# An encoder block with 64 experts: gate and up in plain fp32 on two column tiles, three expert slots

## The chip, the cores and the metric

One core of one Trainium2 chip runs the whole kernel. The metric is device microseconds of an execution: 1450.84 us, median of 3 runs (1450.58 to 1451.16), before the change. All data are fp32.

## The reference

The input is x, 512 tokens of 1024 values. A token mixer comes first, then a mixture of experts, then a last norm:

```python
h = rmsnorm(x, g_mix)
u, v, cb, cc, xc, ga, gb = split(h @ w_in)          # 1024 -> 7 x 1024
y_a = spatial_gate(gelu(u), gelu(v), w_s, b_s, g_sgu)   # chunks of 128 tokens
y_b = cb * short_conv(cc * xc, w_conv)              # 3 taps
x = x + (sigmoid(ga) * y_a + sigmoid(gb) * y_b) @ w_out
h2 = rmsnorm(x, g_ffn)
# router: best of 8 groups, then the best 2 of its 8 experts, with weights
for e in range(64):                                  # only the rows routed to e
    y[rows_e] = (silu(h2[rows_e] @ w_gate[e]) * (h2[rows_e] @ w_up[e])) @ w_down[e]
x = rmsnorm(x + weight0 * y0 + weight1 * y1, g_final)
```

w_gate[e] and w_up[e] are 1024 x 512, w_down[e] is 512 x 1024: 2.10 MB each, 6.29 MB an expert, 403 MB in all. The 512 tokens give 1024 assignments, 16 an expert on average.

## The kernel before

**First stage.** Eight chunks j of 128 columns, each with seven projections (`project`, `mix_act`, `mix_dve`); their weights are split into a rounded fp32r part (hi) and a remainder (lo), so that three fast fp32r matmuls stand for one fp32 matmul. Then `out_proj`, the norm, the store of h2 to DRAM (h2_rows), router logits and routing for four tiles t of 128 tokens, interleaved by hand (lines 623 to 642 on TensorE). The scratch of this stage (h_hi, h_lo, m_hi, m_lo, in_hi) lies in the tiles that the experts' weights use later.

**Tables.** For each expert a column of up to 64 (CAP) token numbers is made (tok_tab, id_tab). If an expert had more rows, the whole loop over experts would run again (`passes`); here it runs once.

**Experts.** Each expert n takes a slot s = n mod 2 of gu_raw (gate in 2s, up in 2s + 1) and dn_raw. For each:

- GpSimd gathers its rows of h2 from DRAM into xg[s] (`gather`, line 431).
- TensorE transposes them into bank 6 (`transpose_rows`, line 651); ScalarE copies them out as hi (`x_hi`, line 831), VectorE takes the remainder (`x_lo`, line 1133). Hi and lo stand side by side as 128 columns of xs.
- Weights are split in 8 units of 128 x 1024: ScalarE rounds to w_hi (`hi_unit`, line 826), VectorE subtracts (`lo_unit`, line 1128). A ring of 4 units lies between them and TensorE.
- `product` (line 662) multiplies xs with w_hi and w_lo of each unit. Rows 0 to 63 of the result are the hi rows' product, rows 64 to 127 the lo rows'; lines 851, 1146 and 867, 1152 add them (g_sum, u_sum). Gate has bank s, up has bank 2 + s.
- Silu on ScalarE (line 860), gate times up on VectorE (line 1156), four transposes (line 674), their copy (line 837).
- `down` (line 686) is plain fp32: the left half of the columns goes to partitions 0 to 63 of bank 4, the right half to partitions 64 to 127 of bank 5. Lines 843 and 1139 copy the halves to ye[s].
- GpSimd scatters ye[s] to y_rows in DRAM (`scatter`, line 436).

The order on each engine is written out. TensorE works on gate and up of expert n with the transposes and down of expert n - 1 between them:

```python
product(n, s, 0, s)
transpose_rows(i_next, 1 - s); hid_transposes(n - 1)
product(n, s, 1, 2 + s)
down(n - 1, i_prev, 1 - s)
```

**Loads.** All weight loads are issued by SP, in order, each behind the semaphore that frees its place. Expert 0 is loaded in the first stage. Up and down of expert 1 go out after `out_proj`, gate of expert 1 only once the first gather has landed:

```python
sp.wait_ge(gathered[0], 16)
load_gate_up(1, 1, 0)
```

After that `load_next_gate_up` waits until the lo units of gate (of up) of expert n - 2 are made (lo_done), and `load_next_down` until its down product is done (down_done). g_final is loaded when the last expert's units are made (line 366). After the last scatter y_rows come back (line 371), and `combine` and `finish` write the output.

## Time and profile before

| | |
|---|---|
| median of 3 runs | 1450.84 us (1450.58 to 1451.16) |
| profiled execution | 1451.17 us, span 1449.5 us |
| TensorE busy | 1259.7 us, 87% of the span |
| VectorE busy | 1056.8 us, 73% |
| ScalarE busy | 843.2 us, 58% |
| GpSimd busy | 376.4 us, 26% |
| mean granted TensorE clock | 0.967 |
| DMA | 459.82 MB, 317 GB/s on average |

The span goes from the first to the last instruction of the one profiled execution; the execution's own time has 1.7 us more around it. The granted clock is a share of 2.4 GHz: 1.00 is 2.4 GHz, 0.50 is 1.2 GHz. PE is TensorE, PEld its weight loads, DVE VectorE, ACT ScalarE, POOL GpSimd, SP SyncE; a q behind a name is that engine's sequencer. Matmuls overlap and their ends are modelled, so a busy PE is not one at its peak.

### The profile page before, as it was taken

How to read it: one execution, taken by the hardware profiler on the slowest of the kernel's cores; microseconds unless marked ns; L12 is line 12 of the kernel's file. 1: busy time of each engine (PE TensorE's matmuls, PEld its weight loads, DVE VectorE, ACT ScalarE, POOL GpSimd, SP SyncE). 2: the span in 40 equal slices, each digit the busy share in tenths (PEclk: the TensorE clock that was granted, in tenths of full speed). 3: DMA queues.
4: the chain of work that ended last, by engine and by line, in shares of the span. 5: the costliest groups of instructions: out<-in, count | busy, mean ns of one | idle time of the engine just before them, and what ended most of it. 6: DMA issues, size and time to landing. Idle time of an engine off the chain costs nothing.

```text
span 1449.5 us, 19191 instructions
## 1 busy us (share of the span) xinstructions
PE 1259.7 (87%) x5606; PEld 798.2 (55%) x5606; DVE 1056.8 (73%) x1369; ACT 843.2 (58%) x1073; POOL 376.4 (26%) x290
## 2 busy tenths in 40 slices
PE   7999999999759988888888888888889888888880
PEld 6888888888646444444444544444444544444440
DVE  5755555554769888777777887887887887788774
ACT  6333322332268677676667766776776776676651
POOL 0000000000035423323333343333233234334321
PEclk9999999999879999999999999999999999999995
DMA  8532323333369999999999999999999999999954
GB/s 288 216 99 87 101 87 94 95 103 129 144 221 393 412 409 418 411 405 409 405 408 415 415 411 420 413 416 416 405 412 413 403 413 408 406 401 416 407 193 175
DMA packets 73809, 459.82 MB, mean 317 GB/s; under 512 B 11200, under 2 KB 11200, under 8 KB 57280
## 3 DMA queue, kind: packets, MB, share of 16 engines
q1 hardware_dynamic: 68512, 451.23, 78.8%
q0 software_dynamic: 5280, 8.40, 1.7%
q8 instruction: 7, 0.11, 0.0%
q14 instruction: 10, 0.08, 0.0%
HBM read 453.63 MB, written 10.81 MB: 320 GB/s over the span
## 4 chain that ended last, share of the span: by engine, by line
DMA 53%; PE 27%; DVE 8%; issue 6%; ACT 4%; POOL 1%; SPq 0%; DVEq 0%; ACTq 0%; POOLq 0%
DMA gu_raw<-in_w_gate 52%; PE bank L513 14%; PE y_ps L513 6%; DVE w_lo_r L1128 5%; PE bank L585 3%; ACT w_hi L826 2%; PE bank L662 2%; ACT arena L860 1%; PE y_ps L686 1%; PE bank L530 0%; PE bank L607 0%; DMA gu_raw<-in_xT 0%; DVE resid L1205 0%; DMA gu_raw<-y_rows 0%; POOL rst L497 0%
## 5 line engine op out<-in xcount | busy, mean ns | idle before, releaser
L1128 DVE TENSOR_TENSOR w_lo_r<-gu_raw,w_hi 128x1024 fp32r<-128x1024 f32 x512 | 597.3, 1216 | 191.3 <-ACT w_hi L826 191.2
L826 ACT ACTIVATE w_hi<-gu_raw 128x1024 fp32r<-128x1024 f32 x512 | 505.6, 1046 | 281.4 <-DMA gu_raw<-in_w_gate 258.3
L662 PE MATMUL bank<-w_hi,xs 128*128 128x512 f32 x1024 | 459.2, 448 | 122.8 <-DVE w_lo_r L1128 120.6
L662 PE MATMUL bank<-w_lo_r,xs 128*128 128x512 f32 x1024 | 412.5, 403 | 0.0
L436 POOL DMA_INDIRECT y_rows<-arena,sca_idx x64 | 254.9, 3983 | 564.7 <-issue 503.5
L662 PEld LDWEIGHTS bank<-w_hi,xs 128*128 128x128 f32 x1024 | 197.1, 193 | 336.8 <-DVE w_lo_r L1128 185.9
L686 PE MATMUL y_ps<-dn_raw,b_sp 128*64 128x512 f32 x1024 | 233.8, 598 | 0.7 <-ACT b_sp L837 0.7
L662 PEld LDWEIGHTS bank<-w_lo_r,xs 128*128 128x128 f32 x1024 | 198.4, 194 | 26.6
L686 PEld LDWEIGHTS y_ps<-dn_raw,b_sp 128*64 128x64 f32 x1024 | 68.0, 136 | 133.3 <-issue 132.4
L513 PE MATMUL bank<-dn_raw_r,arena_r 128*128 128x512 f32 x320 | 125.4, 392 | 0.0
L513 PE MATMUL bank<-dn_raw_r,w_hi 128*128 128x512 f32 x256 | 102.2, 399 | 9.3 <-DVE gu_raw_r L909 9.3
L513 PE MATMUL bank<-gu_raw_r,w_hi 128*128 128x512 f32 x256 | 100.4, 392 | 0.0
L735 ACT ACTIVATE w_hi<-arena 128x1024 fp32r<-128x1024 f32 x36 | 37.8, 1055 | 84.0 <-DMA arena<-in_w_in 72.9
L431 POOL DMA_INDIRECT arena<-h_rows,gat_idx x64 | 64.0, 1000 | 75.2 <-issue 71.5
L406 POOL TENSOR_TENSOR lnr<-lnv,mhalf 128x4 f32<-128x4 f32 x8 | 8.1, 1009 | 272.2 <-DVE lnv L958 272.2
L513 PEld LDWEIGHTS bank<-dn_raw_r,arena_r 128*128 128x128 f32 x320 | 60.5, 189 | 12.9
L513 PEld LDWEIGHTS bank<-dn_raw_r,w_hi 128*128 128x128 f32 x256 | 48.6, 190 | 18.9 <-issue 9.3
L651 PEld LDWEIGHTS bank<-ident,arena 64*128 64x128 f32 x512 | 37.0, 140 | 34.0 <-issue 34.0
L651 PE MATMUL bank<-ident,arena 64*128 64x64 f32 x512 | 45.8, 230 | 10.9 <-DMA arena<-h_rows,gat_idx 10.9
L513 PEld LDWEIGHTS bank<-gu_raw_r,w_hi 128*128 128x128 f32 x256 | 48.7, 190 | 9.6
L513 PE MATMUL y_ps<-dn_raw_r,w_lo_r 128*128 128x512 f32 x128 | 50.0, 390 | 0.0
L513 PE MATMUL y_ps<-dn_raw_r,arena_r 128*128 128x512 f32 x128 | 49.8, 389 | 0.0
(174 smaller groups left out, 1281.2 us busy)
## 6 DMA issues: line engine op xcount, KB each, us to landing
gu_raw<-in_w_gate SPq DMA_DIRECT2D x64, 2048.0 KB, 25.1
gu_raw<-in_w_up SPq DMA_DIRECT2D x64, 2048.0 KB, 24.5
dn_raw<-in_w_down SPq DMA_DIRECT2D x128, 1024.0 KB, 23.0
arena<-in_w_in SPq DMA_DIRECT2D x56, 512.0 KB, 3.6
gu_raw<-y_rows SPq DMA_DIRECT2D x4, 1024.0 KB, 7.9
arena<-in_w_out SPq DMA_DIRECT2D x7, 512.0 KB, 3.2
gu_raw<-in_xT SPq DMA_DIRECT2D x4, 512.0 KB, 6.9
resid<-in_x SPq DMA_DIRECT2D x1, 2048.0 KB, 7.6
```

The lines of the kernel that those rows point to most:

```text
L406: pool.tensor_tensor(lnr[:], lnv[:], mhalf[:], ALU.pow).then_inc(ln_rstd, 1)
L431: pool.indirect_dma_start(xg[s][0:rows, :], None, h2_dram, bass.IndirectOffsetOnAxis(ap=gat_idx[0:rows, s:s + 1], axis=0), bounds_check=T ...
L436: pool.indirect_dma_start(y_dram, bass.IndirectOffsetOnAxis(ap=sca_idx[0:rows, s:s + 1], axis=0), ye[s][0:rows, :], None, bounds_check=2 * ...
L513: last = pe.matmul(bank[k], w[k][:, c * P:(c + 1) * P], h[:, c, :], start=(c == 0 and w is in_hi and h is h_hi), stop=(c == NC - 1 and w i ...
L585: last = pe.matmul(bank[2 * (t % 2) + h], m, w[:, cols], start=(k == order[0] and i == 0), stop=(k == order[-1] and i == 2))
L651: last = pe.transpose(bank[6][:, c * CAP:(c + 1) * CAP], xg[s][:, c * P:(c + 1) * P], ident[0:CAP, 0:CAP])
L662: last = pe.matmul(bank[b], xs[:, s, u * UC + c, :], part[:, k % RING, c * FE:(c + 1) * FE], start=(u == 0 and c == 0 and part is w_hi), s ...
L686: last = pe.matmul(bank[4 + h][h * CAP:(h + 1) * CAP, :], hidT[:, c, :], dn_raw[:, s, c * D + h * HALF:c * D + (h + 1) * HALF], start=(c = ...
L735: act.activation(in_hi[k], in_raw[k], ACT.Copy).then_inc(in_hi_done, 1)
L826: act.activation(w_hi[:, k % RING, :], gu_raw[:, 2 * s + half, u * UC * FE:(u + 1) * UC * FE], ACT.Copy).then_inc(hi_done, 1)
L860: act.activation(g_act, g_sum, ACT.Silu).then_inc(g_act_ready, 1)
L1128: dve.tensor_tensor(w_lo[:, k % RING, :], gu_raw[:, 2 * s + half, u * UC * FE:(u + 1) * UC * FE], w_hi[:, k % RING, :].bitcast(F32), ALU.s ...
```

## The change

Gate and up no longer use hi and lo parts. The 64 rows of an expert, transposed, are the stationary operand of plain fp32 matmuls; gate's result goes to partitions 0 to 63 of bank b, up's to partitions 64 to 127 of the same bank (b = n mod 2). w_hi, w_lo, their ring, the additions and their semaphores are gone. The room holds a third slot: `ring` has 9 units of 128 x 4096, three for each slot (gate, up, down). TensorE does an expert from gate to down before the next one, with the transposes of the next one's rows between. Gate and up are loaded in halves (row chunks 0 to 3 and 4 to 7), and each half is free again when TensorE has read it. Of experts 1 and 2 all is loaded ahead, no longer held until the first gather has landed. h2 has two buffers in place of four, m_lo is one tile, and g_final is loaded early. Down's two halves share a bank too.

SP, the loads:

```diff
+            def load_gate_up(e, s, h):
+                cs = slice(h * UNIT // 2, (h + 1) * UNIT // 2)
+                for k, w in ((GATE, w_gate), (UP, w_up)):
+                    src = (w[bass.ds(e, 1)].rearrange("o (p c) f -> (o p) (c f)", c=NC)
+                           if not isinstance(e, int) else w[e].rearrange("(p c) f -> p (c f)", c=NC))
+                    sp.dma_start(ring[:, 3 * s + k, cs], src[:, cs]).then_inc(gu_in[s][h], 16)
+            def load_down(e, s, h):
+                src = (w_down[bass.ds(e, 1)].rearrange("o (c p) d -> (o p) c d", p=P)
+                       if not isinstance(e, int) else w_down[e].rearrange("(c p) d -> p c d", p=P))
+                cs = slice(h * NF // 2, (h + 1) * NF // 2)
+                sp.dma_start(ring[:, 3 * s + DOWN, :].rearrange("p (c d) -> p c d", c=NF)[:, cs, :], src[:, cs, :]
+                             ).then_inc(dn_in[s][h], 16)
+            def load_whole(e, s, k):
+                w = (w_gate, w_up)[k][e].rearrange("(p c) f -> p (c f)", c=NC)
+                for h in range(2):
+                    cs = slice(h * UNIT // 2, (h + 1) * UNIT // 2)
+                    sp.dma_start(ring[:, 3 * s + k, cs], w[:, cs]).then_inc(gu_in[s][h], 16)
...
             sp.dma_start(resid[:, :, :], x).then_inc(x_in, 16)
+            load_whole(1, 1, GATE)
...
             sp.wait_ge(o_done, 2 * NT)
-            load_gate_up(1, 1, 1)
-            sp.wait_ge(h2_stored, 16 * NT)
-            sp.wait_ge(h2T_ps, 2 * NT)
-            load_down(1, 1)
+            load_down(1, 1, 0)
+            load_down(1, 1, 1)
+            load_whole(2, 2, GATE)
+            for b in range(2):
+                sp.wait_ge(h2_stored[b], 16 * NT // 2)
             sp.wait_ge(logits, NT)
-            sp.wait_ge(gathered[0], 16)
-            load_gate_up(1, 1, 0)
...
+            load_whole(1, 1, UP)
+            load_whole(2, 2, UP)
+            load_down(2, 2, 0)
+            load_down(2, 2, 1)
+            sp.dma_start(g_fin, g_final.partition_broadcast(P)).then_inc(gf_in, 16)
+            def load_expert(e, freed, s):
+                for h in range(2):
+                    sp.wait_ge(gu_used[h], freed)
+                    load_gate_up(e, s, h)
+                for h in range(2):
+                    sp.wait_ge(dn_used[h], freed)
+                    load_down(e, s, h)
+            with sp.Fori(1, NE // SLOTS) as i:
+                for s in range(SLOTS):
+                    load_expert(SLOTS * i + s, SLOTS * i + s - SLOTS + 1, s)
+            load_expert(NE - 1, NE - SLOTS, 0)
```

GpSimd:

```diff
+                for k in range(3):
+                    gather(k, n0 + k, k % 2)
+                gather(3, n0 + 3, 1)
+                scatter(0, n0, 0)
+                with pool.Fori(0, NE // 2 - 2) as i:
+                    gather(2 * i + 4, n0 + 2 * i + 4, 0)
                     free_rows(i0 + i, 0)
-                    gather(2 * i + 6, n0 + 2 * i + 6, i0 + i + 3, 0)
-                    scatter(2 * i + 2, n0 + 2 * i + 2, i0 + i + 1, 0)
+                    scatter(2 * i + 1, n0 + 2 * i + 1, 1)
+                    gather(2 * i + 5, n0 + 2 * i + 5, 1)
                     free_rows(i0 + i, 1)
-                gather(NE - 1, n0 + NE - 1, i0 + NE // 2 - 1, 1)
-                for k in range(NE - 5, NE):
-                    scatter(k, n0 + k, i0 + k // 2, k % 2)
+                    scatter(2 * i + 2, n0 + 2 * i + 2, 0)
```

TensorE:

```diff
+            def gate_up(n, b, s, loads):
+                pe.wait_ge(xs_ready, n + 1)
+                pe.wait_ge(hid_ready, n + 1)
+                for c in range(NC):
+                    if c % 4 == 0:
+                        pe.wait_ge(gu_in[s][c // 4], 32 * loads)
+                    for k in (GATE, UP):
+                        last = pe.matmul(bank[b][k * CAP:(k + 1) * CAP, :], xs[b][:, c, :],
+                                         ring[:, 3 * s + k, c * FE:(c + 1) * FE], start=(c == 0),
+                                         stop=(c == NC - 1))
+                    if c % 4 == 3:
+                        last.then_inc(gu_used[c // 4], 1)
...
-            def down(n, i, s):
+            def down(n, b, s, loads):
                 pe.wait_ge(hidT_ready, n + 2)
                 for h in range(2):
                     pe.wait_ge(ye_ready[h], n + 1)
                 for c in range(NF):
-                    if c % (NF // 2) == 0:
-                        pe.wait_ge(dn_in[2 * s + c // (NF // 2)], 16 * i + 16)
+                    if c % 2 == 0:
+                        pe.wait_ge(dn_in[s][c // 2], 16 * loads)
                     for h in range(2):
-                        last = pe.matmul(bank[4 + h][h * CAP:(h + 1) * CAP, :], hidT[:, c, :],
-                                         dn_raw[:, s, c * D + h * HALF:c * D + (h + 1) * HALF],
+                        last = pe.matmul(bank[4 + b][h * CAP:(h + 1) * CAP, :], hidT[:, c, :],
+                                         ring[:, 3 * s + DOWN, c * D + h * HALF:c * D + (h + 1) * HALF],
                                          start=(c == 0), stop=(c == NF - 1))
-                        if c == NF - 1:
-                            last.then_inc(down_done[h], 1)
...
+                    if c % 2 == 1:
+                        last.then_inc(dn_used[c // 2], 1)
+            def pe_block(n, i_next, b, s, loads, has_next=True):
+                gate_up(n, b, s, loads)
                 if has_next:
-                    transpose_rows(i_next, 1 - s)
-                if has_prev:
-                    hid_transposes(n - 1)
-                pe.wait_ge(u_summed[s], i + 1)
-                product(n, s, 1, 2 + s)
-                if has_prev:
-                    down(n - 1, i_prev, 1 - s)
+                    transpose_rows(i_next, 1 - b)
+                hid_transposes(n)
+                down(n, b, s, loads)
```

ScalarE and VectorE:

```diff
+            def act_block(n, i, b):
+                act.wait_ge(gu_used[1], n + 1)
+                act.wait_ge(hid_ready, n + 2)
+                act.activation(g_act, bank[b][0:CAP, :], ACT.Silu).then_inc(g_act_ready, 1)
                 act.wait_ge(hidT_ps, n + 2)
...
+                act.wait_ge(dn_used[1], n + 1)
+                act.wait_ge(ye_free[b], i + 1)
+                act.activation(ye[b][:, 0:HALF], bank[4 + b][0:CAP, :], ACT.Copy).then_inc(ye_ready[0], 1)
...
+            def rows_out(n, b):
+                dve.wait_ge(xT_done, n + 3)
+                dve.tensor_copy(xs[b].rearrange("p c r -> p (c r)"), bank[6]).then_inc(xs_ready, 1)
+            def dve_block(n, i, b, has_next=True):
                 dve.wait_ge(g_act_ready, n + 1)
-                dve.tensor_tensor(g_sum, bank[s][0:CAP, :], g_low, ALU.add).then_inc(g_summed[s], 1)
+                dve.wait_ge(hidT_ps, n + 1)
+                dve.tensor_tensor(hid, bank[b][CAP:2 * CAP, :], g_act, ALU.mult).then_inc(hid_ready, 1)
                 if has_next:
-                    x_lo(n + 1, 1 - s)
-                    for u in range(UNITS):
-                        lo_unit(n + 1, i_next, 1 - s, 0, u)
-                dve.wait_ge(u_low_ready, n + 1)
-                dve.tensor_tensor(u_sum, bank[2 + s][0:CAP, :], u_low, ALU.add).then_inc(u_summed[s], 1)
-                dve.wait_ge(u_summed[s], i + 2)
-                dve.wait_ge(g_act_ready, n + 2)
-                dve.wait_ge(hidT_ps, n + 1)
-                dve.tensor_tensor(hid, u_sum, g_act, ALU.mult).then_inc(hid_ready, 1)
-                if has_prev:
-                    y_half(n - 1, i_prev, 1 - s)
+                    rows_out(n + 1, 1 - b)
+                dve.wait_ge(dn_used[1], n + 1)
+                dve.wait_ge(ye_free[b], i + 1)
+                dve.tensor_copy(ye[b][:, HALF:D], bank[4 + b][CAP:2 * CAP, :]).then_inc(ye_ready[1], 1)
```

`load_whole` loads one matrix of an expert in two pieces, `load_down(e, s, h)` one half of down.

## Rows read from the trace of the kernel before

**Rows 1.** Page part 2, whole span: GB/s in 40 slices of 36.2 us.
```profile
GB/s 288 216 99 87 101 87 94 95 103 129 144 221 393 412 409 418 411 405 409 405 408 415 415 411 420 413 416 416 405 412 413 403 413 408 406 401 416 407 193 175
```

**Rows 2.** Page part 4, chain of waits: shares by engine.
```profile
DMA 53%; PE 27%; DVE 8%; issue 6%; ACT 4%; POOL 1%; SPq 0%; DVEq 0%; ACTq 0%; POOLq 0%
```

**Rows 3.** Stretches: us, busy and count per engine, granted clock, DMA share, GB/s.
```profile
390.00:400.00 10.00, 4.12 (x23) 3.85 (x22) 6.89 (x42) 1.34 (x4) 0.00 (x0) 0.50 0.83 342
400.00:410.00 10.00, 0.37 (x4) 0.24 (x3) 6.20 (x15) 4.44 (x5) 5.08 (x3) 0.50 0.02 4
410.00:415.00 5.00, 2.06 (x10) 1.76 (x11) 0.69 (x1) 0.60 (x1) 2.10 (x3) 0.50 0.65 197
415.00:420.00 5.00, 5.00 (x13) 3.91 (x12) 2.32 (x2) 2.59 (x3) 0.00 (x0) 0.51 1.05 347
420.00:425.00 5.00, 5.00 (x27) 3.71 (x26) 4.51 (x6) 4.80 (x6) 1.34 (x2) 1.00 0.99 404
480.00:1380.00 900.00, 783.81 (x3423) 423.36 (x3421) 711.64 (x741) 624.33 (x797) 307.70 (x226) 0.99 1.01 410
1420.00:1425.00 5.00, 0.00 (x0) 0.00 (x0) 2.35 (x2) 0.00 (x0) 0.00 (x0) 0.50 1.01 411
```

**Rows 4.** Line 276 (gate loads), 420 to 1420 us: durations, first and last start.
```profile
L276 SPq MOVE gu_raw<-in_w_gate x60: 29/29/38, 442.3 to 1365.5; - x60
```

**Rows 5.** Page parts 3 and 6: bytes of a queue; DMA issues by tile.
```profile
q0 software_dynamic: 5280, 8.40, 1.7%
...
dn_raw<-in_w_down SPq DMA_DIRECT2D x128, 1024.0 KB, 23.0
...
gu_raw<-y_rows SPq DMA_DIRECT2D x4, 1024.0 KB, 7.9
```

**Rows 6.** Groups of instructions: count | busy, mean ns | idle before, releaser.
```profile
L662 PE MATMUL bank<-w_hi,xs 128*128 128x512 f32 x1024 | 459.2, 448 | 122.8 <-DVE w_lo_r L1128 120.6 <-DVE xs L1133 1.6
...
L686 PE MATMUL y_ps<-dn_raw,b_sp 128*64 128x512 f32 x1024 | 233.8, 598 | 0.7 <-ACT b_sp L837 0.7
...
L1156 DVE TENSOR_TENSOR arena<-arena 64x512 f32<-64x512 f32 x64 | 43.7, 683 | 2.4 <-DVE arena L1152 0.2
...
L860 ACT ACTIVATE arena<-arena 64x512 f32<-64x512 f32 x64 | 39.4, 615 | 5.8 <-DVE arena L1146 5.8
```

**Rows 7.** Timeline, 1397 to 1424 us: start, duration, instruction [idle before].
```profile
1399.18 0.47 PE L662 MATMUL bank<-w_hi,xs 128*128 128x512 f32 x1 [1.47 <-DVE w_lo_r L1128]
...
1400.26 0.63 PE L662 MATMUL bank<-w_lo_r,xs 128*128 128x512 f32 x1
...
1408.19 0.46 PE L674 MATMUL bank<-ident,arena 64*128 64x64 f32 x4
...
1408.87 0.36 ACT L837 ACTIVATE b_sp<-bank 128x256 f32<-128x256 f32 x1
...
1409.37 3.65 PE L686 MATMUL y_ps<-dn_raw,b_sp 128*64 128x512 f32 x16 [0.72 <-ACT b_sp L837]
```

**Rows 8.** Timeline, 383 to 426 us.
```profile
385.90 0.43 SPq L276 DMA_DIRECT2D gu_raw<-in_w_up  x1
...
387.28 3.66 PE L607 MATMUL bank<-wr,gu_raw 128*128 128x72 f32 x16
...
407.93 1.19 POOL L431 DMA_INDIRECT arena<-h_rows,gat_idx  x1 [1.24 <-issue]
...
411.25 0.82 SPq L276 DMA_DIRECT2D gu_raw<-in_w_gate  x2
...
411.32 1.08 PE L651 MATMUL bank<-ident,arena 64*128 64x64 f32 x8 [10.95 <-DMA arena<-h_rows,gat_idx]
...
413.07 0.69 DVE L1133 TENSOR_TENSOR xs<-bank,xs 128x512 fp32r<-128x512 f32 x1 [6.42 <-ACT xs L831]
...
414.03 0.76 PE L662 MATMUL bank<-w_hi,xs 128*128 128x512 f32 x1 [1.63 <-DVE xs L1133]
```

**Rows 9.** Tile gat_idx, 380 to 470 us (first seven gathers): issue to landing.
```profile
DMA to landing us min/median/max: 3.3/7.6/8.7
```

More of the change, by code:

```diff
@@ L55 @@
 MAXPASS = T // CAP
-UNITS = 4
-UC = NC // UNITS
-RING = 4
+SLOTS = 3
+UNIT = NC * FE
+GATE, UP, DOWN = range(3)
+WP = NC * P
 EPS = 1e-6
@@ L165, in build @@
         rms_diag = tmp[:, 1, :].rearrange("p (n q) -> p n q", n=NT)
-        rms_all, rms_sq = (w_lo_f[:, RING - 1, i * T:(i + 1) * T] for i in range(2))
+        rms_all, rms_sq = (ring[:, 8, 3 * WP + i * T:3 * WP + (i + 1) * T] for i in range(2))
         v_all = w_sp_r[:, 0:4, :].rearrange("p a (b e) -> p (a b) e", e=NE)
@@ L198, in build @@
         w_in_in = [sem(f"w_in_in{k}") for k in range(KINDS + 1)]
-        gu_in = [sem(f"gu_in{k}") for k in range(4)]
-        dn_in = [sem(f"dn_in{k}") for k in range(4)]
+        gu_in = [[sem(f"gu_in{s}{h}") for h in range(2)] for s in range(SLOTS)]
+        dn_in = [[sem(f"dn_in{s}{h}") for h in range(2)] for s in range(SLOTS)]
         consts = sem("consts")
@@ L353, in _ @@
                     n0 = NE * p
-                    load_next_gate_up(0, n0, 0)
-                    load_next_gate_up(1, n0 + 1, 1)
-                    load_next_down(0, n0, 0)
-                    with sp.Fori(1, NE // 2) as i:
-                        for s in range(2):
-                            load_next_gate_up(2 * i + s, n0 + 2 * i + s, s)
-                            load_next_down(2 * i + s - 1, n0 + 2 * i + s - 1, 1 - s)
-                    load_next_down(NE - 1, n0 + NE - 1, 1)
-            scatters, blocks = sp.to_reg(16 * (NE // 2) * n_pass), sp.to_reg(NE * n_pass)
-            sp.wait_ge(np_ready, 1)
-            sp.wait_ge(lo_done[2 * UNITS - 1], blocks)
-            sp.dma_start(g_fin, g_final.partition_broadcast(P)).then_inc(gf_in, 16)
+                    for s in range(SLOTS):
+                        load_expert(s, n0, s)
+                    with sp.Fori(1, NE // SLOTS) as i:
+                        for s in range(SLOTS):
+                            load_expert(SLOTS * i + s, n0 + SLOTS * i + s - SLOTS + 1, s)
+                    load_expert(NE - 1, n0 + NE - SLOTS, 0)
+            scatters = sp.to_reg(16 * (NE // 2) * n_pass)
             sp.wait_ge(np_ready, 1)
@@ L413, in _ @@
             pool.wait_ge(xg_clear, 2)
-            pool.wait_ge(h2_stored, 16 * NT)
+            for b in range(2):
+                pool.wait_ge(h2_stored[b], 16 * NT // 2)
             def size_class(b):
@@ L501, in _ @@
         def _(pe):
-            for s_ in (vT_done, z_done, *xT_done, *unit_used, hidT_ps, *down_done):
+            for s_ in (vT_done, z_done, xT_done, xT_done, hidT_ps):
                 pe.sem_inc(s_, 1)
@@ L595, in h2_transposes @@
                     for c in range(4):
-                        last = pe.transpose(bank[4 + h][:, c * P:(c + 1) * P], h2p[:, t, 4 * h + c, :], ident[:])
+                        last = pe.transpose(bank[4 + h][:, c * P:(c + 1) * P], h2p[:, t % 2, 4 * h + c, :], ident[:])
                     last.then_inc(h2T_ps, 1)
@@ L652, in transpose_rows @@
                                         ident[0:CAP, 0:CAP])
-                last.then_inc(xT_done[s], 1)
-            def product(n, s, half, b):
-                for u in range(UNITS):
-                    k = half * UNITS + u
-                    pe.wait_ge(lo_done[k], n + 1)
-                    for c in range(UC):
-                        for part in (w_hi, w_lo):
-                            last = pe.matmul(bank[b], xs[:, s, u * UC + c, :],
-                                             part[:, k % RING, c * FE:(c + 1) * FE],
-                                             start=(u == 0 and c == 0 and part is w_hi),
-                                             stop=(u == UNITS - 1 and c == UC - 1 and part is w_lo))
-                    last.then_inc(unit_used[k], 1)
+                last.then_inc(xT_done, 1)
+            def gate_up(n, b, s, loads):
[10 more added lines that the diff above has]
+                        last.then_inc(gu_used[c // 4], 1)
             def hid_transposes(n):
-                hid_n, copied = pe.to_reg(n + 2), pe.to_reg(n + 1)
+                hid_n, copied = pe.to_reg(n + 3), pe.to_reg(n + 1)
                 pe.wait_ge(consts, 10)
```

275 lines of the change are left out of this document (79 added, 196 removed).

## The prediction

> **What bounds the kernel now.** I read the page first. Its GB/s row is near 100 up to slice 10 and over 400 from slice 13 on [rows 1], so the kernel has two stages, and TensorE's 87% is an average over both. The chain of waits puts 53% of the span on DMA [rows 2]. There are about 410 us of projection and routing, bound by TensorE and dependences, and then about 1000 us in which 64 experts' weights stream in. The table of stretches confirms it: from 480 to 1380 us the DMA share is 1.01 and the rate 410 GB/s, while TensorE is busy 784 of 900 us [rows 3]. Queue SP issues a gate load 60 times from 442.3 to 1365.5 us [rows 4]; that is 59 steps, so **15.65 us per expert**. One expert is 3 x 2.10 MB of weights and 8.40/64 = 0.13 MB of gathers and scatters [rows 5], 6.42 MB, and 6.42 MB at 410 GB/s is 15.66 us. The pace is the pace of DMA. The split into hi and lo on ScalarE and VectorE, and the 122.8 us in which TensorE waits for it [rows 6], fit under that.
>
> The stream has a hole ahead of it, 4 GB/s from 400 to 410 us [rows 3], and a long tail: TensorE works on until 1409.37 + 3.65 = 1413.0 [rows 7]. The 410 GB/s the change does not touch, as the same bytes come in. What it can move is when the stream starts, what is on chip by then, and how long work goes on after its last byte. And it must not make an expert cost TensorE more than the stream allows, since it turns the overlap of neighbouring experts into one chain.
>
> **TensorE's time per expert after.** Gate and up are 8 row chunks x 2 matmuls, and a plain fp32 matmul is 2 instructions (down has 8 matmuls per expert and 1024 instructions over 64 experts [rows 6]). Down is already of the new kind, 64 columns in each of two column tiles: 16 instructions in 3.65 us, of 0.60 us each [rows 6, 7], so eight pairs start (3.65 - 0.60)/7 = 0.43 us apart. Gate and up are 16 such pairs: 16 x 0.43 + 0.2 = **7.1 us**. Not shown in the trace is that both tiles write one PSUM bank (down writes two). Bounds: 0.43 us a pair if that is harmless; 0.86, 14 us in all, if the tiles then take turns. I take 0.43, the row of the same instruction.
> Then comes a chain in which TensorE has only transposes to do. Silu 0.61 and gate times up 0.68 [rows 6]; four transposes 0.46 and their copy 0.36 [rows 7]; the hops are 0.27 from VectorE to TensorE (413.07 + 0.69 to 414.03 [rows 8]), 0.22 from the transposes to ScalarE and 0.14 back (1408.65 to 1408.87, 1409.23 to 1409.37 [rows 7]). Sum **2.7 us**. The next expert's eight row transposes lie inside it (1.1 us even at 1.2 GHz [rows 8]), and the copy of those rows, 0.7 on VectorE behind the multiplication, has 3 us until it is wanted. Down adds 3.5. An expert costs 7.1 + 2.7 + 3.5 = **13.3 us** on TensorE, against 15.65 for its weights. ScalarE and VectorE have three operations of 0.4 to 0.7 us left, so neither can bind. GpSimd issues a gather a full expert ahead of its use, as now.
>
> **The start.** GATE of expert 1 goes out behind the x load; its 5.1 us (2.10 MB at 410 GB/s) lie in slices with 144 GB/s or less [rows 1], so they cost nothing. At 385.9, where now up of 1 goes [rows 8], go down of 1 and GATE of 2; once the last logits are there (387.28 + 3.66 = 390.9 [rows 8]) follow up of 1, up and down of 2 and g_final: 5 x 2.10 + 0.52 = 11.0 MB from 385.9. At 410 GB/s this keeps the queue full until about 414. Three experts are then loaded; now, when the gate of 1 is issued at 411.25, it is 1 2/3. The price is the first gather: issued at 407.93, it lands now in 3.3 us with DMA idle. The early gathers took 3.3 to 8.7 us, median 7.6 [rows 9]. I take 7.6, as it rides in a full queue: landed 415.5. Transposes 1.1, copy 0.7, hop 0.3: gate and up of expert 0 start at 417.6 (now 414.03). TensorE is at 1.2 GHz from 390 to about 419.9 (granted clock 0.50, 0.51, then 1.00 [rows 3]), 5.8 us into its work. If it goes as now, it does 6.7 pairs of 0.86 in that time and the other 1.3 of the first half at 0.43: the first half is read at 424.0, and only then may expert 3 be issued. From issue to flow it was 1.35 us (issue 411.25, 985 KB moved by 415 [rows 3, 8]). **The stream restarts at 425.3.** Slots then come free every 13.3 us, faster than 15.65, so it has no further hole.
>
> **The end.** 61 experts x 15.65 = 954.7 us: last byte at 1380.0. The last gate and up piece of expert 63 lands 5.1 us (2.10 MB) before it, at 1374.9; second half 3.6, chain 2.7, down 3.65: TensorE ends at 1384.9, **28.1 us before the 1413.0 of now**. Of these, 8 come from the stream (62.33 experts from 412.6 would end at 1388, 61 from 425.3 end at 1380), and 20 from the tail: 25 us of work behind the stream's end now, 5 after. From the end of the last down product to the end of the span it is 1449.5 - 1413.0 = 36.5 us of scatter, loads and norm, unchanged: span **1421.4**. The profiled execution took 1451.17 us beside its span of 1449.5, so 1423.1; the median of the runs is 0.33 below that: **1422.8 us**.
>
> **Pieces of 1 MB.** Each gate and up load goes as two of 1 MB. Down already goes so, in the same 410 GB/s, and the loads of y_rows, 1 MB each, run at 411 [rows 3, 5]. So nothing is charged. The bound on the bad side is the 342 GB/s of 390 to 400 us [rows 3]. The Trainium skill's page "DMA: Bandwidth & Descriptors" (section "Bandwidth") speaks against this edit: 1 MB moved at 341 GB/s, 16 MB at 425. By it an expert would take 18.8 us, an estimate, and the kernel would be slower. The row shows queued pieces of 1 MB at the rate of the stream, so the row and the page differ, and I go by the row.
>
> **The rivals.**
> *TensorE becomes the bound through its clock.* It will wait in pieces: for a half, twice in the chain, for down. After 1.47 us of idling at 1397.7 its matmuls went from 0.47 to 0.63 us within 1.1 us of work [rows 7], which is the lower clock. Over 480 to 1380 the mean clock is 0.99 [rows 3]: at most 27 us at the lower level in 58 experts, with 2 us of waits for VectorE in each [rows 6]. After, an expert has some 1.6 us of idling around 1.1 us of transposes, and the wait for data. Expert 0's slow start adds 2.9, so TensorE ends at 420.5 + 64p. It binds when that exceeds 1384.9, p = 15.07, and the kernel is slower than now from 420.5 + 64p = 1413, **p = 15.5 us**. That needs a mean clock of 0.84 over the 11.7 us of work beside 1.6 of idling (11.7/0.84 + 1.6). At 0.78, p = 16.6: 420.5 + 1062 + 36.5 + 1.3 = 1520 us. Against it: at 1.2 GHz TensorE would be busy nearly all the time, and at 419.9 it was raised again after 5.8 us of work. The skill's page "TensorE: Matmul & The Clock Gate" (section "HAM oscillation") names this pattern, bursts with waits for DMA between them, as one that brings the clock down again and again. By it this rival would win; the row of 0.99 shows how rare the lower level is with waits of a similar sort.
> *The two tiles take turns in one bank.* p = 13.3 + 6.9 = 20.2: 420.5 + 1293 + 38 = 1751 us.
> *The pieces are slow.* 342 GB/s, 18.8 us an expert: 425.3 + 1147 + 4.9 + 38 = 1615 us.
> *No gain.* Hops and issue that I count short bring p to 15.5: 1451 us.
> *More gain.* With VectorE and ScalarE off the memory the stream runs at 415 GB/s, 15.47 us an expert: 1412 us. Against it, y_rows come at 411 with all engines nearly idle [rows 3].
>
> **How the numbers follow.** Forecast 0.81, more gain 0.05, clock 0.08, turns 0.01, slow pieces 0.02, no gain 0.03. Rates 1% up or down move the forecast by 10 us, the first gather by 4, a spell at 1.2 GHz at the end by 2: its own range is 1408 to 1438. The 80% range is 1405 to 1440, since the other cases hold little and lie far off. 0.2% is 2.9 us, about what a measurement here can tell. Faster 0.87, same 0.02, slower 0.11.
>
> **What would show it.** Right: DMA share 1.01 from about 425 to 1380 and 15.65 us between SP's gate loads; the first gate matmul near 417.6; pairs 0.43 apart; 2.7 us from the last gate matmul to the first of down; the last down product at 1385. Wrong: TensorE busy throughout with the DMA share below 0.97 (clock or turns), a granted clock under 0.87 there, a spacing above 15.8 at full DMA share (pieces), or a hole in the stream after 425.

## The result, and the profile after

The changed kernel takes **1437.12 us** (median, 1434.23 to 1441.97) against 1450.58 for the one before on the same chip: ratio 0.9914, 95% interval 0.9891 to 0.9937. It is faster by 13.5 us. The forecast was 28.0 us; the sign is right, the time lies inside the range of 1405 to 1440, and half of the gain is missing. All times below are medians beside the kernel before on the same chip; the spans and rows are of one profiled execution each. After, that one took 1436.02 us with a span of 1434.3.

The page of the kernel after, GB/s in 40 slices and the weights' queue (packets, MB, share of 16 engines), answers to [rows 1]:

```profile
GB/s 288 219 102 88 89 101 88 89 116 184 113 357 403 405 410 407 404 408 410 406 405 412 413 410 414 409 414 410 407 406 410 402 406 404 407 405 410 406 212 176
q1 hardware_dynamic: 86944, 451.23, 80.3%
```

Slice 12 has 357 where 221 stood: the hole is mostly filled. But the plateau, which the forecast left alone, is a little lower than before. The stretches say it exactly (columns as in [rows 3]):

```profile
400.00:410.00 10.00, 0.00 (x0) 0.00 (x0) 1.23 (x8) 0.00 (x0) 2.54 (x4) 0.50 1.00 397
410.00:415.00 5.00, 3.97 (x16) 1.96 (x18) 0.69 (x1) 0.00 (x0) 1.11 (x2) 0.50 1.03 359
415.00:420.00 5.00, 5.00 (x20) 1.49 (x18) 0.00 (x0) 0.00 (x0) 0.00 (x0) 0.81 0.44 134
420.00:425.00 5.00, 2.64 (x20) 1.18 (x16) 1.38 (x2) 2.01 (x3) 1.30 (x3) 1.00 0.98 393
480.00:1360.00 880.00, 739.46 (x3404) 260.37 (x3406) 117.02 (x169) 123.95 (x197) 123.58 (x225) 0.91 1.02 408
...
1375.00:1380.00 5.00, 2.35 (x20) 1.18 (x18) 1.39 (x2) 2.25 (x3) 0.18 (x1) 0.95 0.74 298
1380.00:1385.00 5.00, 5.00 (x18) 1.57 (x20) 0.00 (x0) 0.00 (x0) 0.00 (x0) 0.71 0.30 125
1385.00:1390.00 5.00, 5.00 (x26) 1.56 (x24) 0.69 (x1) 0.59 (x1) 0.86 (x1) 1.00 0.17 56
```

Three things are to be seen. The stream pauses only around 415 to 420, and is back some 6 us before the 425.3 of the forecast. From 480 to 1360 it runs at 408 GB/s at full share. And it has no sharp end: the mean share falls from 1375 on, and still 56 GB/s move at 1385 to 1390.

The timeline after, start and end (start, duration, instruction, [idle before]), answers to [rows 7, 8]:

```profile
403.64 1.19 POOL L423 DMA_INDIRECT arena<-h_rows,gat_idx  x1 [1.25 <-issue]
410.06 1.08 PE L644 MATMUL bank<-ident,arena 64*128 64x64 f32 x8 [10.47 <-DMA arena<-h_rows,gat_idx]
412.12 7.30 PE L656 MATMUL bank<-ring,arena 128*64 128x512 f32 x22 [0.97 <-DVE arena L1063]
418.31 0.35 SPq L271 DMA_DIRECT2D ring<-in_w_gate  x1
...
1372.48 3.65 PE L656 MATMUL bank<-ring,arena 128*64 128x512 f32 x16 [1.28 <-DMA ring<-in_w_up]
1376.07 0.71 PE L644 MATMUL bank<-ident,arena 64*128 64x64 f32 x8
1378.96 0.43 PE L668 MATMUL bank<-ident,arena 64*128 64x64 f32 x4 [2.18 <-issue]
1379.86 5.13 PE L680 MATMUL y_ps<-ring,arena 128*64 128x512 f32 x16 [0.47 <-ACT arena L808]
1384.83 7.03 PE L656 MATMUL bank<-ring,arena 128*64 128x512 f32 x32
1393.41 0.43 PE L668 MATMUL bank<-ident,arena 64*128 64x64 f32 x4 [1.54 <-issue]
1394.39 3.65 PE L680 MATMUL y_ps<-ring,arena 128*64 128x512 f32 x16 [0.55 <-ACT arena L808]
```

The arithmetic is what the forecast priced: 32 gate and up instructions in 7.03 us, 16 of down in 3.65, two column tiles in one bank without loss. From the last gate matmul (1384.83 + 7.03) to the first of down it is 2.53 us. TensorE ends at 1398.04; 1434.3 is 36.3 behind it. So the tail behind TensorE is as forecast too, and the miss lies wholly in the 13.1 us between 1384.9 and 1398.0.

The last load of gate and up, issued at 1364.32, tells when the data were there (line 271, 1364 to 1366 us, issue to landing):

```profile
DMA to landing us min/median/max: 11.0/17.1/23.1
```

It landed at 1364.3 + 23.1 = 1387.4. The forecast had 1374.9.

Groups of the kernel after (count | busy, mean ns | idle before, releaser) show one thing that nobody asked for:

```profile
L656 PE MATMUL bank<-ring,arena 128*64 128x512 f32 x2048 | 464.0, 603 | 27.2 <-DMA ring<-in_w_up 26.0 <-DVE arena L1063 1.0
L806 ACT ACT_TABLE_LOAD x32 | 41.1, 1283 | 261.3 <-PE bank L656 261.3
```

In every second expert ScalarE loads a table ahead of silu, 1.28 us in the middle of the chain. And TensorE waits for data only 26.0 us in all: from 412.12 to 1398.04 are 64 experts of 15.40 us, 0.41 of them such waits, so an expert costs it about 15.0. So two explanations were open: the stream sets the time after all (theory S), or TensorE does, through its lower clock and the table loads (theory T).

### The profile page after: what moved, and what is told of

The parts are those of the page before. It is cut to its first block and busy times, and to the rows that moved or that the text cites. A ratio compares the mean times of both kernels' runs of the same rounds, so it can differ in the third digit from the quotient of the medians.

```text
span 1434.3 us, 16997 instructions
## 1 busy us (share of the span) xinstructions
PE 1208.8 (84%) x5606; PEld 610.7 (43%) x5606; DVE 389.5 (27%) x729; ACT 279.1 (19%) x399; POOL 161.4 (11%) x290
## 3 DMA queue, kind: packets, MB, share of 16 engines
q1 hardware_dynamic: 86944, 451.23, 80.3%
## 5 line engine op out<-in xcount | busy, mean ns | idle before, releaser
L656 PE MATMUL bank<-ring,arena 128*64 128x512 f32 x2048 | 464.0, 603 | 27.2 <-DMA ring<-in_w_up 26.0
L680 PE MATMUL y_ps<-ring,arena 128*64 128x512 f32 x1024 | 303.4, 747 | 33.7 <-ACT arena L808 33.7
L656 PEld LDWEIGHTS bank<-ring,arena 128*64 128x64 f32 x2048 | 148.8, 139 | 334.0 <-issue 279.6
L506 PE MATMUL bank<-ring_r 128*128 128x512 f32 x640 | 200.6, 395 | 9.1 <-DVE ring_r L845 9.1
L680 PEld LDWEIGHTS y_ps<-ring,arena 128*64 128x64 f32 x1024 | 85.8, 168 | 202.4 <-issue 189.4
L506 PEld LDWEIGHTS bank<-ring_r 128*128 128x128 f32 x640 | 120.0, 190 | 33.4 <-issue 9.1
L506 PE MATMUL bank<-ring_r,arena_r 128*128 128x512 f32 x320 | 125.5, 392 | 0.0
L428 POOL DMA_INDIRECT y_rows<-arena,sca_idx x64 | 56.9, 889 | 428.0 <-issue 404.9
L837 DVE TENSOR_TENSOR arena_r<-arena,ring_r 128x1024 fp32r<-128x1024 f32 x62 | 75.4, 1219 | 29.3 <-ACT ring_r L722 29.3
L506 PE MATMUL y_ps<-ring_r 128*128 128x512 f32 x256 | 79.0, 390 | 0.0
## 6 DMA issues: line engine op xcount, KB each, us to landing
ring<-in_w_gate SPq DMA_DIRECT2D x128, 1024.0 KB, 15.8
```

The lines of the kernel that those rows point to most:

```text
L428: pool.indirect_dma_start(y_dram, bass.IndirectOffsetOnAxis(ap=sca_idx[0:rows, s:s + 1], axis=0), ye[s][0:rows, :], None, bounds_check=2 * ...
L506: last = pe.matmul(bank[k], w[k][:, c * P:(c + 1) * P], h[:, c, :], start=(c == 0 and w is in_hi and h is h_hi), stop=(c == NC - 1 and w i ...
L656: last = pe.matmul(bank[b][k * CAP:(k + 1) * CAP, :], xs[b][:, c, :], ring[:, 3 * s + k, c * FE:(c + 1) * FE], start=(c == 0), stop=(c == ...
L680: last = pe.matmul(bank[4 + b][h * CAP:(h + 1) * CAP, :], hidT[:, c, :], ring[:, 3 * s + DOWN, c * D + h * HALF:c * D + (h + 1) * HALF], s ...
L837: dve.tensor_tensor(in_lo[k], in_raw[k], in_hi[k].bitcast(F32), ALU.subtract).then_inc(in_lo_done, 1)
```

## The experiments

| kernel | us | ratio to before [95%] | TensorE's last product ends | steady step, us an expert |
|---|---|---|---|---|
| before | 1450.6 | 1 | 1413.0 | 15.81 |
| after | 1437.1 | 0.9914 [0.9891, 0.9937] | 1398.0 | 15.89 |
| e1_silu_first | 1435.3 | 0.9890 [0.9873, 0.9906] | 1397.3 | 15.90 |
| e2_whole_loads | 1437.1 | 0.9901 [0.9878, 0.9924] | 1400.8 | 15.51 |
| e3_stream_alone | 1432.2 | 0.9869 [0.9852, 0.9885] | 1393.2 | 15.89 |
| e4_silu_and_filler | 1435.4 | 0.9891 [0.9875, 0.9908] | 1396.8 | 15.88 |
| e5_alone_whole | 1427.2 | 0.9841 [0.9823, 0.9858] | 1387.8 | 15.81 |
| e6_alone_no_rows | 1368.4 | 0.9432 [0.9416, 0.9447] | 1338.6 | 15.05 |
| e7_two_slots | 1448.0 | 0.9982 [0.9973, 0.9992] | 1409.3 | 15.88 |
| e8_whole_16k | 1426.9 | 0.9831 [0.9814, 0.9847] | 1388.8 | 15.54 |
| e9_alone_no_gathers | 1383.9 | 0.9537 [0.9521, 0.9553] | 1353.6 | 15.23 |
| e10_alone_no_scatters | 1413.9 | 0.9746 [0.9730, 0.9762] | 1383.0 | 15.74 |
| e11_before_no_rows | 1382.9 | 0.9530 [0.9514, 0.9546] | 1354.4 | 14.91 |
| e12_halves_16k | 1425.9 | 0.9830 [0.9813, 0.9846] | 1387.8 | 15.59 |
| e13_direct_rows | 1438.4 | 0.9916 [0.9900, 0.9933] | 1400.5 | 16.00 |

The runs were made on several chips, on which the kernel before took 1450.6 to 1451.5 us. The steady step is worked out from the issues of gate on SP: from that of expert 12 (its first piece) to that of expert 63, divided by 51. Before: (1365.55 - 559.16)/51 = 15.81; after: (1357.12 - 546.64)/51 = 15.89. Issues can run ahead of the data. In e2, e8 and e12 the issue of expert 12 still took only 0.33 to 0.34 us, in the others of the new kind 1.8 to 2.5, and the step flatters these three: from expert 12 to 63 their gate and up landed 15.79, 15.59 and 15.68 us apart, against 15.88 in the kernel after and 15.80 in e5.

**Is it TensorE?** e1 takes the table loads away, by loading silu's table once ahead of the loop:

```diff
+                act.activation(sq_dump[:, 0:1], ones[:, 0:1], ACT.Silu)
                 with act.Fori(0, NE // 2) as i:
```

> One Silu on a single column is put ahead of ScalarE's loop over experts, so that the loop is entered with Silu's table and needs no reload in every second expert (32 reloads of 1.28 us in the changed kernel). Theory D (the stream of weights sets the end; TensorE has slack): only the chain behind the last weights gets shorter, 1434 to 1438 us, at most 2 us faster than the changed kernel. Theory T (TensorE's own time per expert, chain and low clock included, sets the pace at 15.0 to 15.4 us): the reload costs 0.64 us per expert and one spell at 1.2 GHz behind each long pause, 64 x 0.64 = 41 us less on TensorE, so the end falls by 8 us or more until the stream stops it, 1420 to 1428 us.

Measured: 1435.33 us (1435.19 to 1435.72), clock 0.95 in place of 0.91 in the stream, no table load left in the loop. The gain is 1.8 us, inside the spread of the kernel after. 41 us of table loads, gone, gave next to nothing.

e4 adds to e1 eight short matmuls per expert, five ahead of the hidden rows' transposes and three behind, whose results nobody reads:

```diff
+                keep_warm(5)
                 hid_transposes(n)
+                keep_warm(3)
                 down(n, b, s, loads)
```

> e1 and, in the two pauses of each expert's chain, five and three idle fp32r matmuls of 256 columns into an unused bank (their result is not read), so that TensorE does not pause there. Theory T by the clock: granted clock back from 0.90 to 0.97 or more in the stream, 5 to 12 us faster than e1 alone if TensorE still binds there. Theory D: clock rises, time as e1 within 2 us.

Measured: 1435.44 us (1434.82 to 1435.97) at a granted clock of 0.98 in the stream. The clock is up and the time is that of e1. The clock is not the cause.

e3 goes to the end of this line, on top of e1: of gate and up only row chunks 3 and 7 are multiplied, of down only 1 and 3, with all waits and loads in place.

```diff
+                    if c % 4 != 3:
+                        continue
...
+                    if c % 2 == 0:
+                        continue
```

> Leaves out three quarters of the gate and up matmuls and half of the down matmuls (the first of each pair or group of row chunks), and has the Silu of e1; every load, gather and scatter stays. TensorE then needs some 7 us per expert and never binds. Theory D: spacing of experts stays at 15.7 to 15.8 us, the end falls only by the shorter tail, 1418 to 1428 us. Theory T: the stream runs at 15.65 us per expert or better, and the end falls to about 1408 to 1415 us.

Measured: 1432.20 us (1431.41 to 1432.78). TensorE now idles before each half until the data are there. Its stretches, and its waits at the end:

```profile
480.00:1300.00 820.00, 462.74 (x1452) 143.17 (x1452) 107.30 (x155) 80.76 (x155) 113.03 (x207) 0.56 1.02 408
1370.00:1375.00 5.00, 4.03 (x18) 1.72 (x16) 1.38 (x2) 0.97 (x2) 0.18 (x1) 0.50 0.99 401
1375.00:1380.00 5.00, 3.13 (x10) 0.67 (x8) 0.69 (x1) 0.59 (x1) 0.11 (x1) 0.73 0.38 156
1380.00:1385.00 5.00, 0.95 (x6) 0.17 (x4) 0.00 (x0) 0.00 (x0) 0.74 (x1) 0.61 0.27 95
```

```profile
1384.83 1.98 PE L658 MATMUL bank<-ring,arena 128*64 128x512 f32 x4 [4.04 <-DMA ring<-in_w_up]
```

Two thirds of TensorE's products gone, no hole at 415, and only 4.9 us gained on the kernel after. The last half of gate and up lands at 1384.8, where the forecast had 1374.9. Such landings are 15.86 us apart over 58 experts (464.98 for expert 5 to 1384.83 for expert 63). Theory T falls; the pace is that of the stream, and it is 15.9, not 15.65. Note that the mean share falls from 1375 while pieces still land ten us later. The trace has the reason: a load raises its semaphore sixteen times, and the time of each is kept. In e3 the marks of one second half of gate and up lie 4.7 us apart, first to last, for expert 3, 18.7 for expert 30, and stay near 19 to expert 60. In the kernel before, those of one gate load go from 1.4 us (expert 2) to 15.8 (expert 30) and stay near 16. So the parts of the stream drift apart by some 14 us over the first 30 experts, and a piece is there only with the last of them.

**Is it the size of the pieces?** e2 loads gate and up whole (2 MB, one semaphore) in the kernel after; e5 does so in e3.

```diff
-                    sp.dma_start(ring[:, 3 * s + k, cs], src[:, cs]).then_inc(gu_in[s][h], 16)
+                    sp.dma_start(ring[:, 3 * s + k, :], src).then_inc(gu_in[s][0], 16)
```

> Gate and up are loaded whole (2 MB a piece) as before, with the three slots and all else of the changed kernel. If the pieces of 1 MB slow the stream (or its issue on SP, 2.2 us each against 0.35), the spacing of experts falls from 15.8 to 15.65 us and the kernel gets 5 to 10 us faster (1427 to 1432). If they cost nothing, the coarser release of slots and the later start of each expert's first half make it 1 to 5 us slower (1438 to 1442).

> e3 (three quarters of gate and up and half of down left out) with gate and up loaded whole, 2 MB a piece. In e3 the second halves of two experts landed 15.86 us apart, against 15.65 us between loads before. Theory P (each extra DMA costs the stream some 0.1 us): the spacing falls to 15.65 us or less and the kernel to 1418 to 1424 us. Theory L (the pace of 15.86 is not that of the pieces but of three slots in flight, or of the chip): spacing 15.8 to 15.9, 1430 to 1435 us.

Measured: e2 1437.10 us (1435.10 to 1440.75), no difference to the kernel after. It has the higher rate (412 GB/s from 480 to 1360), but a slot comes free only when both halves are read, and the stream restarts later: SP issues gate of expert 3 at 421.57, not 418.31. Its last gate and up still land at 1384.4, 3.0 us before those of the kernel after, yet TensorE ends 2.8 us later. Behind that landing it has the whole of gate and up to do, 7.0 us in place of 3.6, and its last down took 5.35 us in place of 3.65, as at the lower clock. e5, where TensorE hardly counts, 1427.24 us (1425.85 to 1429.99), 5.0 below e3: the steady step goes from 15.89 to 15.81, and 61 x 0.08 = 4.9. So the pieces cost 0.08 us an expert, with the runs of a partition halved along with them (8 KB, not 16 KB). The two ran on different chips, whose kernel before took 1451.5 and 1451.0 us: of the 5.0 us some 0.5 may be that.

**What is the third slot worth?** e7 is e1 with two slots and nothing of expert 2 loaded ahead.

```diff
-SLOTS = 3
+SLOTS = 2
```

> The changed kernel with Silu first (e1), but two slots: expert 2 is not loaded ahead, each expert's halves wait for TensorE two experts back. Theory D (stream bound): the third slot is worth what is loaded ahead, one expert of 15.7 us less the hole it leaves, so 8 to 14 us slower than e1, 1443 to 1450 us. Theory L: with two slots the 16 DMA engines drift less apart, the tail behind the mean end of the stream (12 us in the changed kernel) shrinks, and the time is within 4 us of e1.

Measured: 1448.03 us (1446.48 to 1450.16), 12.7 above e1. Beside before the ratio is 0.9982 [0.9973, 0.9992]: the plain fp32 products on two slots, with the table fix, gain 2.6 us, and the third slot with what it lets load ahead gains about 13. Its steady step is 15.88: a third slot moves the start, not the pace.

**What sets the pace?** e6 is e3 without gathers and scatters (memsets give their semaphores, the last norm reads the stored h2 rows):

> e3 without the indirect DMAs: no expert's rows are gathered, none scattered (a one-element memset stands for each), and the last loads read h2_rows in place of y_rows. If the 0.13 MB of rows per expert cost what their bytes do, 0.32 us of 15.86, the spacing falls to 15.55 and the kernel to 1408 to 1414 us. If they land unevenly on the 16 DMA engines and so hold up the slowest, the spacing falls further, to 15.3 or less, below 1400 us. If neither, 1430.

Measured: 1368.40 us (1368.27 to 1369.78), 63.8 below e3, for 2% of the bytes. Its stretches:

```profile
480.00:1300.00 820.00, 476.36 (x1518) 148.90 (x1516) 112.89 (x163) 84.89 (x163) 28.94 (x218) 0.56 1.02 418
1325.00:1330.00 5.00, 1.08 (x4) 0.20 (x4) 0.00 (x0) 0.00 (x0) 0.18 (x1) 0.73 1.00 408
1330.00:1335.00 5.00, 2.77 (x10) 0.94 (x12) 0.69 (x1) 0.97 (x2) 0.00 (x0) 0.50 0.56 224
1335.00:1340.00 5.00, 3.55 (x8) 0.65 (x8) 1.38 (x6) 0.59 (x1) 0.17 (x1) 0.50 0.00 0
```

Same share, 418 GB/s in place of 408, and a sharp end: full up to 1330, nothing from 1335. The sixteen marks of a second half of gate and up stay 5.2 to 5.3 us apart from expert 6 to expert 63. The drift and the ragged end of e3 come with the rows. TensorE ends 54.6 us earlier: 61 x 0.84 = 51 of it are the step, the rest is the earlier start, as no gather is waited for. The other 9 are behind TensorE, where no scatter is waited for. e9 and e10 leave out one kind each:

> The kernel with thinned matmuls (e3_stream_alone, 1432.2 us), with the 64 gathers left out as well; the scatters stay. It leaves out three quarters of the gate and up products, half of the down products and the gathers, so its output is not the reference's. Gathers and scatters together cost 63.8 us there (1432.2 to 1368.4). If what costs is the bytes and packets themselves, gathers and scatters are alike (4.2 MB each) and this kernel takes about 1400 us, with landings of gate and up about 15.5 us apart. If it is the scatters, whose writes go to DRAM, that hold up single DMA engines, it takes 1420 or more and the stream still ends raggedly; if it is the gathers, about 1380 or less with a clean end.

> The mirror image: e3_stream_alone with the 64 scatters left out and the gathers kept, the last norm reading the stored h2 rows in place of y_rows (same bytes). Output not the reference's. Bytes and packets alike: about 1400 us. Scatters at fault: 1380 or less, with a clean end of the stream. Gathers at fault: 1420 or more. If the two costs add up, the savings of this kernel and of the one without gathers sum to the 63.8 us of both.

Measured: without gathers 1383.86 us (1383.46 to 1386.31), without scatters 1413.91 (1412.89 to 1415.26). They save 48.3 and 18.3, together 66.6 against 63.8 of both. Alike they are not, and no case of the expectations fits: both ends stay ragged. The rate from 480 to 1300 is 418 GB/s without gathers and 408 without scatters, at equal bytes: the gathers alone take the 10 GB/s. The steady step goes from 15.89 to 15.23 without gathers, 0.66 us, and to 15.74 without scatters, 0.15. Either kind is 0.066 MB an expert, 0.16 us at 408 GB/s: the scatters cost their bytes, the gathers four times theirs.

e11 asks it of the kernel before, with all its arithmetic:

> The kernel before, all its arithmetic kept, with gathers and scatters left out (memsets give the semaphores, the last norm reads the stored h2 rows), so its output is not the reference's. If the stream of weights sets the pace of the kernel before too, and row traffic costs it what it costs the new one (0.6 to 0.8 us an expert), it gains 35 to 45 us: 1405 to 1415. If the rows only cost their bytes (2% of 15.65 us), it gains 20: 1430. If the split of the weights or TensorE is close behind the stream, it gains less than 10: above 1440.

Measured: 1382.90 us (1382.15 to 1383.65), 68.3 below before; more than any theory gave. TensorE's end moves by 58.6 us; the rest is time behind it, since the end has no scatter to wait for. Steps are 14.91 us, and so even that from the 12th expert on groups of six give 14.90 to 14.92; the sixteen marks of a gate load stay 1.2 to 2.0 us apart, where they went to 16. So the stream bounds the kernel before as it does the one after: the split of the weights can go at 14.91.

e13 replaces each gather in e3 by a direct load of the first 16, 32 or 64 rows on the same queue:

```diff
-                pool.indirect_dma_start(xg[s][0:rows, :], None, h2_dram,
-                                        bass.IndirectOffsetOnAxis(ap=gat_idx[0:rows, s:s + 1], axis=0),
-                                        bounds_check=T - 1, oob_is_err=False).then_inc(gathered[s], 16)
+                pool.dma_start(xg[s][0:rows, :], h2_dram[0:rows, :]).then_inc(gathered[s], 16)
```

> e3_stream_alone (thinned matmuls, 1432.2 us) with each indirect gather replaced by a direct load of the first 16 (32, 64) rows of h2 on GpSimd's queue: the same number of bytes, the same queue, no index. Its rows are the wrong ones, so its output is not the reference's. If the cost of the gathers is their being indirect, this kernel comes near the one without gathers: 1385 to 1392 us and 416 to 418 GB/s between 480 and 1300. If it is the rows as such (4 KB reads on that queue), it stays at 1425 to 1432 and 408 GB/s. Landings of the second halves are then 15.3 or 15.8 us apart.

Measured: 1438.40 us (1437.74 to 1439.79), 405 GB/s, steps of 16.00 us. The edit moved more bytes than I had written: 10.82 MB on GpSimd's queue, not 8.40, as an indirect gather here moves only the rows in use (4.2 MB for 1024 rows of 4 KB). Those 2.4 MB are 0.09 us an expert, most of the step from 15.89 to 16.00. So the rows cost as much when no index picks them: it isn't the indirectness. Whether it is the 4 KB per row, the queue, or the place that they are read from, was not tried.

**A version that beats both.** e8 is e1 with whole gate and up, and with down as one load in which a partition holds 16 KB in a row (row 4p + c of down in partition p, the transposes of the hidden rows take every fourth column). e12 has only the new down, with gate and up in halves as in e1.

```diff
-                src = (w_down[bass.ds(e, 1)].rearrange("o (c p) d -> (o p) c d", p=P)
-                sp.dma_start(ring[:, 3 * s + DOWN, :].rearrange("p (c d) -> p c d", c=NF)[:, cs, :], src[:, cs, :]
-                             ).then_inc(dn_in[s][h], 16)
+                src = (w_down[bass.ds(e, 1)].rearrange("o (p c) d -> (o p) (c d)", c=NF)
+                sp.dma_start(ring[:, 3 * s + DOWN, :], src).then_inc(dn_in[s][0], 16)
```

> Silu first, gate and up whole, and down as one DMA of 2 MB with rows of 16 KB (row index 4p + c in place of 128c + p; the transposes of hid read with a step of 4). Three DMAs an expert in place of six. Theory P: spacing 15.5 us or less, and in spite of the later release of slots (the whole of gate and up is read before a load goes out) 1425 to 1432 us. Theory L: as e2, 1436 to 1440 us.

> The table fix (e1_silu_first, 1435.3 us) with gate and up still in halves of 1 MB, and only down changed: one load of 2 MB with 16 KB a partition instead of two of 1 MB with 4 KB pieces. It is what separates the steps from 1435.3 to 1426.9 (e8_whole_16k). If the long runs of down are what raises the rate from 408 to 417 GB/s, this kernel takes 1425 to 1429, since it also restarts the stream earlier. If it is the size of the pieces of gate and up, 1432 to 1435. In either case the experts' weights come at 410 GB/s or more between 480 and 1360 us.

Measured: e8 1426.85 us (1425.32 to 1427.97), e12 1425.90 (1425.60 to 1427.05), 9.4 below e1. e12 from 480 to 1360 us and its queue:

```profile
480.00:1360.00 880.00, 737.11 (x3450) 264.41 (x3446) 119.13 (x172) 89.59 (x172) 124.61 (x227) 0.95 1.01 414
```

```profile
q1 hardware_dynamic: 61344, 451.23, 79.0%
```

The same 451.23 MB in 61344 packets, not 86944, at 414 GB/s, not 408; the landings are 15.68 us apart in place of 15.88. The last gate and up land at 1376.1, 11.3 us before those of e1 (1387.4), and the time falls by 9.4; of the rest, 1.6 are the last down, 5.27 us at a lowered clock in place of 3.65. Halves for gate and up lose nothing against whole ones here. e12 takes 0.983 of the time before; with e8, which can't be told from it, it is the best of the kernels that do the whole work. The edit changes two things, one load in place of two and runs of 16 KB in place of 4 KB. Making one load of two gained 0.08 us an expert for gate and up together (e5), so most of the 0.20 here should be the runs; a version with the one and not the other was not run.

## Why the prediction was half right

**Right.** The bound (the stream, now shown by e3 and e6), the price of the products (0.43 us a pair, also in one bank), the chain (2.53 us without a table load, 2.7 forecast), the 36.5 us behind TensorE (36.3), the restart of the stream after one pause, and that much of the gain is a matter of what is on chip when the experts start (e7: the third slot is about 13 of the 16 us of e1). An expert costs TensorE about 15.0 us and not the 13.3 of the forecast, as table loads and a granted clock of 0.91 come on top; that this cost next to nothing is owed to the stream, which was slower still.

**The step that failed: "15.65 us per expert", and from it "61 experts x 15.65 = 954.7 us: last byte at 1380.0".** [rows 4] gives only the first and the last issue of gate, and the forecast divided by 59. The timeline of SP in the kernel before, read issue by issue, shows what that hides:

```profile
442.38 0.36 SPq L276 DMA_DIRECT2D gu_raw<-in_w_gate  x1
...
454.74 0.35 SPq L276 DMA_DIRECT2D gu_raw<-in_w_gate  x1
...
479.87 0.35 SPq L276 DMA_DIRECT2D gu_raw<-in_w_gate  x1
...
495.64 0.35 SPq L276 DMA_DIRECT2D gu_raw<-in_w_gate  x1
...
1365.55 0.35 SPq L276 DMA_DIRECT2D gu_raw<-in_w_gate  x1
```

The first three steps are 12.5 us ((479.87 - 442.38)/3): slots come free there faster than data come. The other 56 are (1365.55 - 479.87)/56 = **15.82 us**. The mean of the two kinds is 15.65. It was taken for proven because 6.42 MB at 410 GB/s gives 15.66. But that rate is a mean over 16 DMA engines, and data are there only with the last one, which fell back by some 14 us over the first 30 experts. With rows a step is longer than bytes over mean rate: 15.89 in e3 against 6.42/0.408 = 15.74. Without rows the drift is gone and the gap is closed: e6's 15.05 is just 6.29 MB at 418 GB/s.

The sizes: 61 x 0.17 = 10.4 us of the miss are this step. The second is **"so nothing is charged"** for the 1 MB pieces: 0.08 us an expert by e3 and e5, 4.9 us. The Trainium skill's page "DMA: Bandwidth & Descriptors" (section "Bandwidth"), which the forecast weighed, has the right sign, smaller transfers slower. Its 341 GB/s were measured on transfers issued from GpSimd; queued one behind the other on SP, those of 1 MB ran at 408 GB/s here against 411 with whole gate and up, so the size of its price doesn't hold for this stream.

**The tail was misread too.** "25 us of work behind the stream's end now, 5 after" sets the stream's end before at 1388. In the trace of the kernel before the last piece of down landed at 1404.9, 8.1 us before TensorE's end at 1413.0; after, it landed at 1392.6, 5.4 before the end. So of the 15.0 us by which TensorE ends earlier, 12.3 come from the stream and 2.7 from the tail, where the forecast had 8 and 20. This is the same mistake seen from the end: 62.33 x 15.65 puts the last byte too early.

**What went the other way.** The start was 5.7 us better than forecast, 419.6 against 425.3. "Issued at 407.93" and "7.6, as it rides in a full queue" were too dear: the first gather goes out at 403.64 and has landed by 410.06. The first half is read at 418.3. The hole of 134 GB/s between 415 and 420 ([rows 3] had 4 GB/s for ten us) is what is left. That the time still fell inside the range is helped by this: it took off a part of what the pace put on.

The landings close the sum. By the forecast the second half of gate and up of expert 3 lands at 1374.9 - 60 x 15.65 = 435.9; it landed at 431.9, 4.0 us earlier. From there to expert 63 such landings are (1387.4 - 431.9)/60 = 15.93 apart, 0.28 more than 15.65: 16.5 us later. So the last one is 12.5 us late, and TensorE ends 10.6 behind it in place of 10.0: together the 13.1. The two errors above, 0.17 and 0.08, are 0.25 of the 0.28. The table load and the slow down product of expert 62 (5.13 us, not 3.65, at a granted clock of 0.71) matter little: TensorE starts gate and up of expert 63 at 1384.83 and would wait for their second half until 1387.4, so they can cost 0.9 us at most.

**The rivals.** *TensorE's clock*: its premise came true, its price didn't. The mean clock fell from 0.99 [rows 3] to 0.91, and stayed near 0.89 from 700 us on. The Trainium skill's page "TensorE: Matmul & The Clock Gate" (section "HAM oscillation") describes such a fall for bursts of matmuls with waits for DMA between them. The trace agrees that pauses go with the lower clock, though here they are those of the chain: e1 shortens them and has 0.95, e4 fills them and has 0.98. But the work an expert needs at that clock was still under the step of 15.9, and e4, with 0.98, is not faster than e1. *Tiles take turns*, *slow pieces* at 342 GB/s and *no gain* fall. *More gain, 415 GB/s*: the new kernel has VectorE and ScalarE mostly idle and runs at 408, and e2, with pieces as large as before, at 412 against 410. So their work held the stream up by 2 GB/s at most; leaving out the rows gave 10 (e6), longer runs 6 (e12).

## What to carry to other kernels

A pace read off first and last issue needs a look at the issues between: early steps can be too short, and a product with a small error times 61 is the forecast. Issues in their turn can run ahead of landings (e2: 15.51 against 15.79). A mean rate over the DMA engines was an upper bound for landings, and the rows' small traffic made the gap. In a kernel bound by its stream look first at what shares the queues and at how long the contiguous runs are, before freeing compute: here the arithmetic rewrite on two slots gave 2.6 us, loading ahead 12.7, one load with longer runs for down 9.4, and the rows' traffic still costs 64, some 51 of it in the pace and most of it the gathers.
